# Encoder layer on eight cores: attention of the first four heads, convolution and layer norm in earlier units, the value rows' slots earlier in the order

**Trace summary.** One profiled execution on the slowest core, in us unless ns is written; L12 is line 12 of the kernel. 1 busy time (PEld: TensorE's weight loads), 2 busy tenths in 40 slices (PEclk: granted clock), 3 DMA queues, 4 the chain that ended last, 5 costly groups with the idle time before them and its releaser, 6 DMA issues.

```text
span 706.5 us, 8470 instructions; the slowest of 8 cores (700.9 to 706.5 us)
## 1 busy us (share of the span) xinstructions
PE 672.8 (95%) x3008; PEld 453.8 (64%) x3008; DVE 587.5 (83%) x850; ACT 554.1 (78%) x878; POOL 0.2 (0%) x4
## 2 busy tenths in 40 slices
PE   9998999999999999999989999999999888889887
PEld 5776777777778887655556666566665545445543
DVE  3668679998977655689989999999998888888986
ACT  4863958888777555679999999999997878778874
POOL 0000000000000000000000000000000000000000
PEclk9999999999999999999999999999999999999999
DMA  8995675555744699999999999999999999999993
GB/s 231 323 325 186 221 247 187 173 186 182 228 138 169 210 329 321 312 332 335 346 348 335 341 332 346 342 338 336 341 344 343 339 334 340 342 339 330 346 337 110
DMA packets 29383, 203.91 MB, mean 289 GB/s; under 512 B 3419, under 2 KB 3419, under 8 KB 5467
## 3 DMA queue, kind: packets, MB, share of 16 engines
q1 hardware_dynamic: 29341, 203.37, 85.7%
HBM read 202.83 MB, written 0.52 MB: 288 GB/s over the span
## 4 chain that ended last, share of the span: by engine, by line
PE 45%; DMA 28%; DVE 17%; ACT 6%; issue 2%; SPq 1%; ACTq 0%; DVEq 0%
DMA w_raw<-w_up_dram 19%; DVE w_low L789 13%; PE acc L1096 9%; PE acc L1098 8%; PE acc L1097 8%; DMA w_raw<-w_in_dram 5%; DMA w_raw<-w_down_dram 5%; PE side L1096 4%; PE side L1098 4%; PE side L1097 4%; ACT w_high L502 4%; PE acc L1323 2%; DVE up_conv L935 1%; ACT up_conv L502 1%; ACT up_middle_tap L502 1%
## 5 line engine op out<-in xcount | busy, mean ns | idle before, releaser
L789 DVE TENSOR_TENSOR w_low<-w_raw,w_high 128x1024 fp32r<-128x1024 f32 x374 | 439.7, 1219 | 83.8 <-ACT w_high L502 81.5
L502 ACT ACTIVATE w_high<-w_raw 128x1024 fp32r<-128x1024 f32 (+1 forms) x378 | 383.8, 1056 | 91.7 <-PE acc L1098 37.8
L1096 PE MATMUL side<-w_high,h_high 128*66 128x512 f32 (+1 forms) x448 | 178.5, 398 | 10.2 <-DVE w_low L789 10.1
L1097 PE MATMUL side<-w_low,h_high 128*66 128x512 f32 (+1 forms) x448 | 176.2, 393 | 0.0
L1098 PE MATMUL side<-w_high,h_low 128*66 128x512 f32 (+1 forms) x448 | 175.9, 393 | 0.0
L1096 PEld LDWEIGHTS side<-w_high,h_high 128*66 128x66 f32 (+1 forms) x448 | 62.7, 140 | 59.7 <-DVE w_low L789 25.1
L1096 PE MATMUL acc<-w_high,h_high 128*128 128x512 f32 x240 | 95.0, 396 | 3.3 <-DVE w_low L789 3.3
L1098 PE MATMUL acc<-w_high,h_low 128*128 128x512 f32 x240 | 94.3, 393 | 0.0
L1097 PE MATMUL acc<-w_low,h_high 128*128 128x512 f32 x240 | 94.2, 393 | 0.0
L1098 PEld LDWEIGHTS side<-w_high,h_low 128*66 128x66 f32 (+1 forms) x448 | 62.7, 140 | 40.9
L1323 PE MATMUL acc<-w_high,hidden_parts 128*128 128x512 f32 x176 | 73.8, 420 | 12.3 <-DVE w_low L789 12.2
(11 more groups left out here) (144 smaller groups left out, 506.6 us busy)
## 6 DMA issues: line engine op xcount, KB each, us to landing
w_raw<-w_up_dram SPq DMA_DIRECT2D x88, 1024.0 KB, 28.4
w_raw<-w_down_dram SPq DMA_DIRECT2D x43, 1024.0 KB, 31.8
w_raw<-w_in_dram SPq DMA_DIRECT2D x39, 1024.0 KB, 6.6
w_raw<-w_out_dram SPq DMA_DIRECT2D x16, 1024.0 KB, 11.3
x_first<-x_t_dram SPq DMA_DIRECT2D x4, 512.0 KB, 10.5
x_raw<-x_t_dram SPq DMA_DIRECT2D x4, 512.0 KB, 21.3
w_raw<-w_in_dram SPq DMA_DIRECT2D x2, 512.0 KB, 9.2
w_raw<-w_down_dram SPq DMA_DIRECT2D x2, 512.0 KB, 30.6
```

Of the source, the lines that this page charges most:

```text
L502: return nc.scalar.activation(*args, **kwargs)
L789: v.tensor_tensor(w_low[:, u % SPLITS, :], raw(u // 2)[:, HALF * half:HALF * (half + 1)], w_high[:, u % SPLITS, :].bitcast(F32), ALU.subtr ...
L1096: mm(bank, high(j), wh, start=first and j == 0, stop=False)
L1097: mm(bank, high(j), wl, start=False, stop=False)
```

**Timings so far.**

| | before |
|---|---|
| median of 3 runs | 709.8 us (709.45 to 710.07) |
| profiled execution, its own time | 708.29 us |
| its span, slowest core | 706.5 us |
| TensorE busy | 672.8 us (95%) |
| VectorE busy | 587.5 us (83%) |
| ScalarE busy | 554.1 us (78%) |
| DMA | 203.91 MB, mean 289 GB/s |
| granted TensorE clock, all cores | 0.994 to 1.000 |

**Task.**

```python
h  = rmsnorm(x, norm1_g)                       # (1, 512, 2048) float32
u  = h @ w_in                                  # 2048 -> 5120
a  = silu(layernorm(dwconv31(val * sigmoid(gate))))          # 1024 channels
b  = dilated_attention(rmsnorm(q), rmsnorm(k), v)            # 8 heads of 128
x  = x + concat([a, b]) @ w_out                # 2048 -> 2048
h2 = rmsnorm(x, norm2_g)
g, val = split(dwconv3(h2 @ w_up))             # 2048 -> 2 x 5632
x  = x + (silu(g) * val) @ w_down              # 5632 -> 2048
```

**Patch.** The tables move the first four heads' scores, probability transposes and value products, the convolution's taps and the layer norm to earlier units. The slots V_HIGH and V_LOW come third and fourth in the order of w_out's loads instead of sixth and seventh. The q rows are kept as two tensors in two places, and the transposes ahead of the layer norm write the PSUM bank of the scores instead of that of the heads' results, with the wait that goes with it.

```diff
-SLOT_ORDER = [0, 1, 2, 4, 5, S_V_HIGH, S_V_LOW, S_CONV, 3, S_KEY_ROWS, 6, 7, 8, 9, S_KEY_HIGH, S_KEY_LOW]
+SLOT_ORDER = [0, 1, S_V_HIGH, S_V_LOW, 2, 4, 5, S_CONV, 3, S_KEY_ROWS, 6, 7, 8, 9, S_KEY_HIGH, S_KEY_LOW]
...
-        q_rows, _ = place("q_rows", [P, C], F32, o)
+        q_first, _ = place("q_rows_first", [P, NCOL], F32, o)
...
+        q_second, _ = place("q_rows_second", [P, NCOL], F32, o)
+        q_rows = (q_first, q_second)
...
-        CONV = {30: 2, 31: 3, 36: 4, 37: 3, 46: 3, 47: 3,
-                50: 4, 51: 2, 58: 1, 59: 3, 64: 2, 65: 1, 70: 1}
+        CONV = {25: 2, 30: 2, 31: 3, 36: 4, 37: 3, 46: 1, 47: 3,
+                50: 4, 51: 3, 58: 1, 59: 4, 64: 1, 65: 1}
...
-        SCORE = [[64, 65, 66, 70], [75, 76, 77, 78]]
-        PROBS = [[66, 68, 70, 72], [77, 78, 79, 82]]
-        PV = [[73, 73, 74, 74], [81, 82, 84, 87]]
-        LN_TURN, LN_BACK = (71, 72), 74
+        SCORE = [[61, 64, 65, 66], [75, 76, 77, 78]]
+        PROBS = [[64, 65, 66, 69], [77, 78, 79, 82]]
+        PV = [[71, 71, 71, 71], [81, 82, 84, 87]]
+        LN_TURN, LN_BACK = (70, 71), 73
...
-                        activate(conv_rows[0:QROWS, NCOL * m:NCOL * (m + 1)], attn_o[0:QROWS, :], ACT.Copy,
+                        activate(conv_rows[0:QROWS, NCOL * m:NCOL * (m + 1)], score[0:QROWS, :], ACT.Copy,
...
-                            pe.wait_ge(q_rows_ready, 2)
+                            pe.wait_ge(max_ready, HB)
...
-                            last = nc.tensor.transpose(attn_o[0:QROWS, P * t:P * (t + 1)], conv[:, KC * m + t, :], ident)
+                            last = nc.tensor.transpose(score[0:QROWS, P * t:P * (t + 1)], conv[:, KC * m + t, :], ident)
...
-                                pe.wait_ge(conv_rows_ready, 2)
+                                pe.wait_ge(q_rows_ready, 2)
```

More of the change, by code:

```diff
@@ L671, in _ @@
                         act.wait_ge(unit_done, u)
-                        activate(q_rows[0:QROWS, NCOL * j:NCOL * (j + 1)], side[0:QROWS, j, :], ACT.Copy,
+                        activate(q_rows[j][0:QROWS, :], side[0:QROWS, j, :], ACT.Copy,
                                  scale=root[0:QROWS, N_X, KEYS:KEYS + 1]).then_inc(q_rows_ready, 1)
                         act.wait_ge(q_rows_ready, j + 1)
-                        activate(q_sq[0:QROWS, NCOL * j:NCOL * (j + 1)], q_rows[0:QROWS, NCOL * j:NCOL * (j + 1)],
+                        activate(q_sq[0:QROWS, NCOL * j:NCOL * (j + 1)], q_rows[j][0:QROWS, :],
                                  ACT.Square).then_inc(q_squared, 1)
@@ L998, in _ @@
                         finish_root(n, QROWS, HB)
-                        rows = q_rows[0:QROWS, cols].rearrange("p (h n) -> p h n", n=P)
+                        rows = q_rows[j][0:QROWS, :].rearrange("p (h n) -> p h n", n=P)
                         v.tensor_tensor(rows, rows, root[0:QROWS, n, 0:HB].unsqueeze(2).broadcast_to([QROWS, HB, P]),
@@ L1143, in side_work @@
                             pe.wait_ge(probs_low_ready, HB)
-                        turn_rows(turn[:, j, :], q_rows[0:QROWS, :], NCOL * j).then_inc(q_turned, 1)
+                        turn_rows(turn[:, j, :], q_rows[j][0:QROWS, :], 0).then_inc(q_turned, 1)
                 for b in range(2):
```

**Predicted.** The prediction took TensorE to set the pace up to unit 82, with the later transfers gated by that unit. It added a 4 us wait to 709.8, less a few tenths from the prefetch: 713.4 us, range 708.5 to 717.5.

**Effect.** Run time went up by 2.5%.

| | before | after |
|---|---|---|
| median of the same chip | 709.89 us | 727.94 us |
| ratio | 1 | 1.0253 (95%: 1.0233 to 1.0273) |
| profiled execution, its own time | 708.29 us | 727.67 us |
| its span, slowest core | 706.5 us | 725.9 us |
| TensorE busy | 672.8 us | 681.4 us (94%) |

The kernel is 18 us slower. VectorE and ScalarE are as busy as before and the bytes moved are the same; the time went into waits of TensorE and into a lower clock.

A forecast was written before the change was run, and what follows sets the result against it.

The forecast's parts named there:

- the end moves with unit 82: At unit 82 the queue waits 13.8 us for the eighth transposed probability tile; everything after it is fetched later.
- the early loads in the value rows' slots are worth about nothing: Slots free three units earlier, two w_out chunks fill idle time such as 225 to 230 us; lead used up at unit 82.
- the layer norm comes some 4 us late at unit 73: At unit 73: 10 us of ScalarE and VectorE work against TensorE's 5.9 us, so a new wait of about 4 us.
- moving the first heads does no more than leave a TensorE without waits as it was: First four heads' earlier units, 170 to 265 us: TensorE always busy, so the move removes no TensorE wait.
- a wait costs its own length: From unit 73 to unit 82: TensorE waits about 4 us and unit 82 slips by as much.

**Why the prediction had the right sign and missed the size.**

I predicted 713.4 us, from one new wait of about 4 us; the kernel took 727.94 us.

The main cause: TensorE, which sets the pace up to unit 82, waits twice for VectorE, 4.1 us at the first score (unit 61) and 4.4 us at the layer norm's way back (unit 73), and in the slowest core runs at half clock three times for some 6 us each, behind both waits and in the middle of the four heads' value products. That is 4.1 + 4.4 + 9.1 = 17.6 us; the time rose by 18.1 us (709.89 to 727.94). The runs that undo it: with the products, the way back and the slot order put back the kernel stands at 1.0081 of before instead of 1.0253; with the scores, the probabilities and the layer norm's first transposes put back too, at 1.0013 (0.9999 to 1.0028). The taps' new units, the split q rows and the other PSUM bank were still in that last kernel, so they cost nothing that can be told.

- That the end moves with unit 82, whose probability transposes release the later loads: right. They came 17.3 us later, and behind them both kernels fetch at the same 340 GB/s.
- That the early loads in the value rows' slots are worth about nothing: not contradicted, and known to some 3 us. With the order of the slots put back alone the ratio was 1.0255 against 1.0253. The idle time at 225 us was filled, at 172 GB/s, but the transfers then stood still from 243.8 to 248.2 us and were at 0.76 of full share from 274 to 290 us, ahead of unit 82, against 1.00 with the order put back.
- That the layer norm comes some 4 us late at unit 73: right, 4.4 us, and not by luck. I had estimated 10 us from the end of unit 71 to the scaled rows, against 5.9 us of work for TensorE; measured were 10.2 us (237.99 to 248.17) and 5.9. The value products that stood in units 73 and 74 had covered the reduction of k and the layer norm on VectorE; moved to unit 71 they stand ahead of the second k half, which that chain waits for. With the way back alone one unit later, the wait went to the k transposes (3.7 us).
- That moving the first heads does no more than leave a TensorE without waits as it was: this is the first step that failed. I put it at nothing, and it cost the wait of 4.1 us. I looked for waits to be removed and did not ask when the first score's input is ready. The trace of before told it: unit 61, where the score was put, began on TensorE, and q's low part, which the score needs, was made on VectorE, at

```profile
186.03 0.40 PE L1096 MATMUL side<-w_high,h_high 128*66 128x512 f32 x1
...
188.45 0.42 DVE L1006 TENSOR_TENSOR q_low<-turn,q_high 128x264 fp32r<-128x264 f32 x1
```

  So some 2.8 us of wait could be read there (188.87 less 186.03), and the extra tap at unit 59 added 1.1 us (four operations and a sum): 3.9 of the 4.1 us that were measured. Taking the four taps of unit 59 out of the way cut the wait only to 1.3 us and made another of 3.2 us. Between 1.0081 and 1.0013 lie 0.7% of the time, which hang on the scores, the probabilities and the layer norm's first transposes together; these runs do not split them further.
- That a wait costs its own length, and that the same work of TensorE costs the same time: the second step that failed, and the larger one, 9.1 us in the slowest core. There each wait of four microseconds was followed by 5.7 and 5.8 us at 1.2 GHz, so it cost 7.0 and 7.3 us. And 3.35 us went in a place with no wait at all: with the four heads' products split two and two over units 71 and 72 the clock stayed at 2.4 GHz there on all eight cores, and the kernel took 1.0167 of before instead of 1.0253 (6.1 us, 1.4 of them from a shorter wait at the layer norm). I gave the products' move no price of its own.

On the clock the Trainium skill, page "TensorE: Matmul & The Clock Gate", section "What's actually happening", gives two levels, set by how busy TensorE has been, and says that the time of a change depends on when the chip happens to look. The trace agrees on the levels (0.50 and 1.00 behind both waits). That two of eight cores went through the 48 products at full clock would fit such chance, but no run here shows what decided it. The fall within gapless products is not what its table's word "Idle" for the low level would suggest, and here the measurement decides.

**What to carry to other kernels.**

When work is moved in a static order, ask two things of each engine's rows: when is the input of the moved work made, and what did the moved work cover where it stood. A wait of an engine that sets the pace may cost far more than its length, when the clock falls behind it: here the waits of 4.1 and 4.4 us cost 1.7 times their length in the slowest core, and in others down to 1.4 times. A wait of 1.3 us in one of the runs was followed by no fall. A busy share of 100% does not show such a loss; the granted clock of short stretches does.

**What the runs showed of the hardware that was not expected.**

TensorE's clock fell to half without a gap: in 48 matmuls of 66 columns, each with its own load of 128x128 weights, the start to start went from 0.11 to 0.21 us in the middle of the run (226.7 us in the slowest core), on six of eight cores in the profiled execution, and stayed so into the long matmuls until 233.4 us. Over the four kernels with such a run of 48 the clock fell in it or within 1 us behind it in 23 of 32 cores. Over the five with two runs of 24, and a unit of long matmuls between them, it fell in one of 40, at the end of the first run. The profile calls TensorE busy through all of it.
